# Reading the first value weights between the token tiles and dealing the first value product between their turns

## What was changed

All of it is in `begin`. The two halves of the value weights are read behind tile 2 instead of behind tile 8, and the rank's weights behind tile 1 instead of tile 3. ACT rounds these weights ahead of the tokens' high parts, and squares the tiles 3 to 8 after both. DVE makes the low parts two at a time between the copies of tiles 2, 3, 4, 5 and 6 instead of after all copies, and PE makes two steps of the product of tile 0 after the transposes of each of the tiles 3, 4, 5 and 6 instead of after those of tile 8. No operation is added or left out.

```diff
+            BETWEEN = {NG: (0, 1), NG + 1: (2, 3), NG + 2: (4, 5), NG + 3: (6, 7)}
...
-                    if i == 3:
+                    if i == 1:
                         sp.dma_start(a_raw.rearrange("p (k n) -> p k n", n=RANK), w_in[:, :, GLA_IN - RANK:]).then_inc(a_in, 16)
-                for half in range(2):
-                    sp.dma_start(S.mix_stage[:, half, :].rearrange("p (k n) -> p k n", n=GLA_DV),
-                                 w_in[:, 4 * half:4 * half + 4, 2 * NQK:2 * NQK + GLA_DV]).then_inc(wv_in[half], 16)
+                    if i == NG - 1:
+                        for half in range(2):
+                            sp.dma_start(S.mix_stage[:, half, :].rearrange("p (k n) -> p k n", n=GLA_DV),
+                                         w_in[:, 4 * half:4 * half + 4, 2 * NQK:2 * NQK + GLA_DV]).then_inc(wv_in[half], 16)
...
-                pe.wait_ge(a_split, 1)
-                for k in range(DK):
-                    pe.wait_ge(lowered, k + 1)
-                    pe.wait_ge(wv_split, k // (DK // 2) + 1)
-                    m = product(pe, S.mix_sums_ps[:, 0, :GLA_DV + RANK], S.mix_x_hi[:, k, :P], S.mix_x_lo[:, k, :P],
-                                va_hi[:, k, :], va_lo[:, k, :], k == 0, k == DK - 1)
-                m.then_inc(S.first_filled, 1)
+                    if i == NG:
+                        pe.wait_ge(a_split, 1)
+                    for k in BETWEEN.get(i, ()):
+                        pe.wait_ge(lowered, k + 1)
+                        pe.wait_ge(wv_split, k // (DK // 2) + 1)
+                        m = product(pe, S.mix_sums_ps[:, 0, :GLA_DV + RANK], S.mix_x_hi[:, k, :P], S.mix_x_lo[:, k, :P],
+                                    va_hi[:, k, :], va_lo[:, k, :], k == 0, k == DK - 1)
+                        if k == DK - 1:
+                            m.then_inc(S.first_filled, 1)
...
-                EARLY = 5
-                for i in range(EARLY):
+                for i in range(NG):
                     square(i)
+                act.wait_ge(a_in, 16)
+                act.copy(a_hi, a_new).then_inc(a_rounded, 1)
+                for half in range(2):
+                    act.wait_ge(wv_in[half], 16)
+                    act.copy(v_part(va_hi, half), v_new(half)).then_inc(wv_rounded, 1)
...
-                act.wait_ge(a_in, 16)
-                act.copy(a_hi, a_new).then_inc(a_rounded, 1)
-                for half in range(2):
-                    act.wait_ge(wv_in[half], 16)
-                    act.copy(v_part(va_hi, half), v_new(half)).then_inc(wv_rounded, 1)
-                for i in range(EARLY, NT):
+                for i in range(NG, NT):
                     square(i)
...
-                for k in range(DK):
-                    dve.wait_ge(rounded, k + 1)
-                    dve.scalar_tensor_tensor(S.mix_x_lo[:, k, :GRP], S.res[:, k, :GRP], S.gains[:, G_MIX0, k:k + 1],
-                                             f32(S.mix_x_hi[:, k, :GRP]), ALU.mult, ALU.subtract).then_inc(lowered, 1)
+                    for k in BETWEEN.get(i + 1, ()):
+                        dve.wait_ge(rounded, k + 1)
+                        dve.scalar_tensor_tensor(S.mix_x_lo[:, k, :GRP], S.res[:, k, :GRP], S.gains[:, G_MIX0, k:k + 1],
+                                                 f32(S.mix_x_hi[:, k, :GRP]), ALU.mult, ALU.subtract).then_inc(lowered, 1)
```

## What the kernel has to compute

```python
hn = _rmsnorm(h, norm_mix[0])            # y = h * rsqrt(mean(h*h) + EPS) * g
z = hn @ w_in                            # (tokens x 1024) @ (1024 x 3088)
q, k, v, g, a = jnp.split(z, [nk, 2 * nk, 2 * nk + nv, 2 * nk + 2 * nv], axis=-1)
```

## Where the time went without the edit

| quantity | before |
|---|---|
| time, median of 3 (lowest to highest) | 2844.79 us (2843.39 to 2846.07) |
| time of the profiled execution | 2843.96 us |
| its span | 2842.2 us |
| PE busy | 2765.8 us (97%) |
| DVE, ACT, POOL busy | 1328.3, 1018.4, 1021.6 us |
| mean granted clock of PE | 0.991 |

### Profiler output for the unedited kernel

How to read it: one execution, slowest core, us unless ns; L and a number is a source line. 1 busy time by engine, 2 the same in 40 slices (tenths; PEclk the granted TensorE clock), 3 DMA queues, 4 the chain that set the end, 5 groups by cost and what they waited for, 6 DMA issues and landing times. The chain is left out here.

```text
span 2842.2 us, 49174 instructions
## 1 busy us (share of the span) xinstructions
PE 2765.8 (97%) x19659; PEld 2608.9 (92%) x19659; DVE 1328.3 (47%) x2407; ACT 1018.4 (36%) x1967; POOL 1021.6 (36%) x676
## 2 busy tenths in 40 slices
PE   7999998999999999999999999998999999999998
PEld 6988887999999999999988888878999999999997
DVE  6433344785556553112344444444875555652113
ACT  6444444433232233112244444444432223322123
POOL 2211213744444446243402121104644444446420
PEclk9999999999999999999999999999999999999999
DMA  6221315432222226120423344336422222235211
GB/s 194 99 90 42 93 49 187 148 110 74 70 71 74 76 91 222 60 92 22 147 86 116 115 127 121 99 108 221 136 85 81 76 72 71 70 116 203 95 53 67
DMA packets 341586, 293.46 MB, mean 103 GB/s; under 512 B 24096, under 2 KB 306736, under 8 KB 340464
## 3 DMA queue, kind: packets, MB, share of 16 engines
q1 hardware_dynamic: 340544, 289.92, 32.2%
q10 hardware_dynamic: 816, 0.39, 0.0%
HBM read 221.26 MB, written 91.01 MB: 110 GB/s over the span
## 5 line engine op out<-in xcount | busy, mean ns | idle before, releaser
L99 PE MATMUL f_ps<-f_x_hi,f_w_hi 128*128 128x288 f32 (+2 forms) x2880 | 893.6, 310 | 10.1 <-POOL f_x_lo L993 5.9
L100 PE MATMUL f_ps<-f_x_hi,f_w_lo 128*128 128x288 f32 (+2 forms) x2880 | 891.2, 309 | 0.0
L101 PE MATMUL f_ps<-f_x_lo,f_w_hi 128*128 128x288 f32 (+2 forms) x2880 | 889.4, 309 | 0.0
L99 PEld LDWEIGHTS f_ps<-f_x_hi,f_w_hi 128*128 128x128 f32 x2880 | 541.3, 188 | 13.9 <-POOL f_x_lo L993 6.4
L101 PEld LDWEIGHTS f_ps<-f_x_lo,f_w_hi 128*128 128x128 f32 x2880 | 543.1, 189 | 1.9
L100 PEld LDWEIGHTS f_ps<-f_x_hi,f_w_lo 128*128 128x128 f32 x2880 | 541.9, 188 | 1.9
L982 POOL TENSOR_TENSOR f_w_lo<-f_w_whole,f_w_hi 128x512 fp32r<-128x512 f32 x136 | 190.9, 1412 | 390.8 <-DVE f_w_whole L1517 171.9
L1694 DVE TENSOR_TENSOR res<-res,f_ps 128x384 f32<-128x384 f32 (+1 forms) x184 | 104.1, 566 | 410.7 <-PE f_ps L101 401.4
L1540 DVE TENSOR_TENSOR res<-f_ps,res 128x288 f32<-128x288 f32 x308 | 140.3, 458 | 208.3 <-PE f_ps L101 199.1
L1540 DVE TENSOR_TENSOR f<-f_ps,f 128x288 f32<-128x288 f32 x308 | 139.9, 457 | 159.0 <-PE f_ps L101 149.3
L99 PE MATMUL f_ps<-f_x_hi 128*128 128x288 f32 (+1 forms) x566 | 175.9, 311 | 11.7 <-DVE f_x_lo L1583 11.7
(11 more groups left out here) (355 smaller groups left out, 5728.8 us busy)
## 6 DMA issues: line engine op xcount, KB each, us to landing
first_operands<-hid_rows SPq DMA_DIRECT2D x44, 576.0 KB, 5.3
f_raw<-in_ffn_w_down SPq DMA_DIRECT2D x48, 384.0 KB, 3.5
hid_rows<-f SPq DMA_DIRECT2D x44, 288.0 KB, 2.1
hid_rows<-res SPq DMA_DIRECT2D x44, 288.0 KB, 2.1
mix_w_stage<-in_gla_w_in SPq DMA_DIRECT2D x24, 512.0 KB, 3.9
f_raw<-in_ffn_w_gate SPq DMA_DIRECT2D x22, 512.0 KB, 4.1
f_raw<-in_ffn_w_up SPq DMA_DIRECT2D x22, 512.0 KB, 5.4
res<-in_ffn_w_gate SPq DMA_DIRECT2D x22, 512.0 KB, 4.1
```

The costliest lines, as they stand in the source:

```text
L99: pe.matmul(out, w_hi, x_hi, start=first, stop=False)
L100: pe.matmul(out, w_lo, x_hi, start=False, stop=False)
L101: return pe.matmul(out, w_hi, x_lo, start=False, stop=last)
```

## A guess before measuring

PE, busy for 97% of the span, was taken as the bound, so its start of steady work in `mixer` counts: 2844.8 + 1.5 (later start) + 1.5 (half clock) = 2847.8 us, range 2842.5 to 2852.

## Measured

The edit hardly moved the run time (+0.3%).

| quantity | before | after |
|---|---|---|
| time, median of 7 runs each (lowest to highest) | 2842.55 us (2840.72 to 2846.07) | 2852.75 us (2850.18 to 2854.15) |
| ratio to before, 95% interval | | 1.003 (1.002 to 1.0041) |
| span of the profiled execution | 2842.2 us | 2849.1 us |
| PE busy | 2765.8 us | 2766.3 us |

What follows compares the result with a forecast made beforehand.

Steps and rivals of the forecast that it cites:

- The lone product leaves the tail of `begin`, but DVE's chain takes its place: In `begin`: 24 matmuls leave the tail; DVE, held until the weights' split ends near 16.6 us, ends near 27.5 us.
- The issue of the keeping comes to hold the barrier: End of `begin`: SP's issue of 3.09 us, formerly hidden, follows DVE's last copy; PE goes on near 32 us.
- PE starts at half clock: Start of `mixer`: after idling some 4 us PE may begin at half clock, 1 to 2 us more.
- the strongest way to slower: In `mixer`: 4.6 MB of `res`, started 8 us later, hold back the gate's small weights; some 3 us more, 2851 us.
- the two terms of the sum: At the start of `mixer`: PE goes on 1.5 us later, and half clock adds 1.5 us.
- The change touches nothing behind the start of `mixer`, so a shift there reaches the end almost whole: From PE's start in `mixer` on: nothing is changed, so a shift there should reach the end almost whole.

Runs made afterwards that it cites:

- the early reads alone: The change without its dealing: DVE makes the low parts after all copies, PE the product after all transposes; 2844.8 us, ratio 1.0006 (0.9997 to 1.0015).

## Review

### Why the prediction had the late keeping right and its price wrong

The main cause of the loss: the copies of the token tiles wait in DVE's queue behind the dealt low parts, so `res` is complete at 29.20 us instead of 19.06 us and its 4.6 MB go out 10 us later. SP's issuing is held while they are under way, so it issues the last of the small reads of `mixer`, the gate's weights among them, at 45.19 us instead of 34.80 us, and ACT has them at 47.87 us instead of by 39.81 us. PE hangs on ACT at that point, and its first gate product comes at 63.7 us instead of 54.1 us. Three runs show it. With the keeping of `res` moved behind those reads, and all else as in the change, the time was 2842.8 us, that of before (2843.07 us). With the keeping ahead of those reads it was 2853.93 us, though PE began `mixer` at 30.90 us and full clock. And in the kernel before, one wait that delays the keeping to 30.41 us gave 2853.59 us. Not tested is the keeping issued by another engine than SP, which would tell SP's held issuing from the load of the transfers themselves.

The prediction was 2847.8 us, with 2842.5 to 2852 as range and 0.84 for a change within 0.2%. The median was 2852.75 us, 0.75 us above the range, and the ratio 1.003 (1.002 to 1.0041) is the slower outcome, to which it gave 0.13; only the interval's lower end touches 0.2%. The step was missed by more than the total: it forecast 3.0 us on top of 2844.8 us, the median of three runs, while seven runs gave 2842.55 us and a step of 10.2 us. That the total came as near as 5 us is in part the luck of a base that was 2.2 us too high. Point by point:

- **The lone product leaves the tail of `begin`, but DVE's chain takes its place.** Right. Split ended at 16.6 us by the forecast and at 17.50 us in the trace; the last copy at 27.5 us by the forecast and at 29.20 us. The six copies and six low parts behind the split were sized well (1.22 us and 0.57 us each); the waits on PE's transposes, 0.66 and 0.48 us, and the later split make most of the rest.
- **The issue of the keeping comes to hold the barrier, 3.09 us.** Right. PE went on at 33.69 us; 32 us was forecast. With the keeping taken out of `begin` it went on at 30.64 us.
- **PE starts at half clock.** Right, granted 0.50 from 33 to 38 us after 6.01 us of idling. The first tile of `mixer` took 39.28 - 33.69 = 5.59 us instead of 33.82 - 30.56 = 3.26 us, 2.3 us more, where 1.5 us stood in the sum.
- **The sum holds PE's late and slow start alone; that the late keeping may hold back the gate's small weights stands outside it, as the strongest way to slower, at some 3 us more.** This is the step that failed. The small weights are no tail risk but the term that sets the end. With the keeping issued ahead of the reads of `mixer`, so that PE started early and at the full clock and only this term was left, the kernel took the full loss, 1.0036 (1.0022 to 1.0049). With ACT's copies moved ahead of its wait for the small weights, so that only the late barrier and the half clock were left, it took 1.0014 (1.0005 to 1.0023). While the small weights are late, the two terms of the sum cost nothing of their own: a PE that starts earlier only waits longer, 9.1 us instead of 2.4 us. What counts is the later of two arrivals, PE's own work and ACT's cast. Along PE's path in the change the late start is 3.1 us, the first half clock 2.3 us, the wait 2.4 us and a second stretch at half clock behind that wait, which the prediction doesn't have, 1.6 us: 9.4 of the 9.6 us. The trace of before allowed an estimate: at the 415 GB/s that a busy window shows there, 4.6 MB take some 11 us, so a keeping that starts at 29 us drains near 40 us; two weights of 512 KB (2.5 us) and the small reads stand behind it, while ACT reaches the small weights at 39.81 us.
- **The change touches nothing behind the start of `mixer`, so a shift there reaches the end almost whole.** This premise let the small weights fall out of the sum, and it doesn't hold. In the change that start shifts by 3.1 us and the medians by 10.2 us; with the keeping ahead of the reads it shifts by 0.3 us and the time rises by 10.6 us; with the early reads alone PE starts 1.2 us earlier and nothing is won. The transfers of `res` reach over that point. What does reach the end is the shift of the first gate product, 9.6 us against 10.2 us in the medians, though in the two profiled executions alone 2.7 us were won back (spans of 2842.2 and 2849.1 us).

One page of the Trainium skill bears on the queue. "DMA: Bandwidth & Descriptors", section "Queues, rings and completion order", states that all transfers which SP issues share one row of rings and that each DMA engine consumes its ring in order. The traces agree for the two reads of 512 KB: from issue to landing they took 12.6 us (median) behind the 4.6 MB and 4.9 us when the keeping was issued behind them. The last of the small reads is late for another reason: it landed 2.7 us behind its issue in the change and 2.8 us before, so the time went by before SP issued it. In the outcome the order decides: ACT cast at 39.88 us when the small reads were issued ahead of the 4.6 MB, and at 49.42 us when they were issued behind.

Why the early reads bring nothing even without the dealing is read from the trace, and no run tests it: with them alone PE begins `mixer` 1.2 us earlier, but the keeping starts 3.5 us later, PE waits 2.3 us for ACT, and the time is 2844.8 us against 2843.07 us, a difference within its interval. Without the late keeping the change as a whole has no gain to give either: with the keeping moved behind the reads PE began `mixer` at 30.64 us against 30.56 us before, because DVE's chain ends at 29.29 us, where the lone product ended at 29.34 us.

### What to carry to other kernels

When a change moves work on an engine that isn't the bottleneck, ask what that engine releases last, and what is queued behind the thing it releases; here the real price of a later copy was paid by a few small reads two steps on. Of several delays that meet at one point take the latest arrival, not the sum. A bulk write that nobody waits for belongs behind the small reads that somebody does, and a wait for small reads belongs behind work that doesn't need them.

### What the runs showed of the hardware

- SP's issue of a transfer takes longer while many bytes are queued: the same two reads of `mixer` were issued in 1.16 us before (1.01 us with the keeping behind them) and in 5.73 us behind the 4.6 MB, with no wait in the program between them. In these runs SP thus could not run ahead of its transfers, and what it had to issue next was delayed as well: the last small read was issued at 45.19 us instead of 34.80 us, and landed 2.7 us later against 2.8 us.
- Two low parts on DVE took 3.60 us beside POOL's split of the weights and 1.13 us without it, while DVE's copy out of PSUM took 1.20 us beside that split and 1.22 us without. "SBUF — State Buffer" of the Trainium skill, section "Who interferes with whom", states that a DVE instruction with two SBUF inputs contends with a GpSimd instruction that reads SBUF, and one with at most one SBUF input outside the modes that use two ports does not; the trace agrees with both.
- PE came back at half clock after 6.01 us and after 4.6 us without work (granted 0.50 in the first 3 to 5.5 us of `mixer`), and at the full clock after 2.9 us (granted 1.00), each time behind the same barrier and into the same products. What PE did ahead of the wait differed between these runs: before the 4.6 us the granted clock was 0.50 already. Nor does the length of the wait decide: in the change a wait of 2.38 us inside `mixer` was followed by a stretch at 0.50 (49.5 to 52 us), and with the early reads alone a wait of 2.34 us at the same product by the full clock (1.00 from 42.8 to 45.3 us).
